# Finer dependency keys and two sets of merge-gate buffers in a hybrid S5 / RG-LRU encoder layer

**Profile.** One profiled execution on the slowest core, in us unless ns is written; L12 is line 12 of the kernel. 1 busy time (PEld: TensorE's weight loads), 2 busy tenths in 40 slices (PEclk: granted clock), 3 DMA queues, 4 the chain that ended last, 5 costly groups with the idle time before them and its releaser, 6 DMA issues.

```text
span 1639.4 us, 23654 instructions; the slowest of 8 cores (1624.4 to 1639.4 us)
## 1 busy us (share of the span) xinstructions
PE 852.0 (52%) x6136; PEld 542.9 (33%) x6136; DVE 601.5 (37%) x1444; ACT 626.6 (38%) x1214; POOL 531.4 (32%) x1094
## 2 busy tenths in 40 slices
PE   0000916615953795279437934773575368546613
PEld 0000902312541354046314621361245234424513
DVE  0029432531363244334423541364136313633421
ACT  0000122552446244634443544256335623463441
POOL 4001004145233413442245233522523351435240
PEclk9999998655786687568757875786578656866756
DMA  9996011311432152235122502351144214314412
GB/s 113 114 129 90 1 64 46 103 31 45 128 121 71 46 168 67 70 88 154 51 69 86 167 27 69 99 165 38 50 120 142 69 33 119 128 58 128 141 41 82
DMA packets 102452, 144.66 MB, mean 88 GB/s; under 512 B 45808, under 2 KB 46320, under 8 KB 101552
## 3 DMA queue, kind: packets, MB, share of 16 engines
q1 hardware_dynamic: 79728, 124.17, 24.6%
q0 software_dynamic: 22592, 18.98, 9.3%
HBM read 146.68 MB, written 19.30 MB: 101 GB/s over the span
## 4 chain that ended last, share of the span: by engine, by line
PE 39%; DVE 14%; ACT 10%; issue 9%; SPq 9%; POOL 7%; another core or an unknown queue 6%; DMA 5%; DVEq 1%; ACTq 0%; POOLq 0%
PE psb L364 38%; SPq L367 9%; ACT arena L355 7%; DVE arena L336 6%; DVE arena L345 4%; POOL arena L367 3%; DMA arena<-w_in_bf 3%; POOL arena L336 2%; ACT L355 2%; DMA arena<-x_all 2%; POOL arena L361 2%; DVE arena L758 1%; PE psb L687 1%; DVE arena L342 1%
## 5 line engine op out<-in xcount | busy, mean ns | idle before, releaser
L364 PE MATMUL psb<-arena 128*128 128x256 bf16 (+2 forms) x3008 | 577.0, 362 | 321.6 <-DVE arena L336 170.9
L364 PEld LDWEIGHTS psb<-arena 128*128 128x128 bf16 (+1 forms) x3008 | 328.2, 123 | 555.4 <-issue 504.9
L367 POOL DMA_DIRECT2D arena<-arena x576 | 282.1, 498 | 167.9 <-ACT arena L359 123.4
L355 ACT ACT_TABLE_LOAD x167 | 214.3, 1283 | 195.2 <-PE psb L364 102.2
L355 ACT ACTIVATE arena<-psb 128x256 bf16<-128x256 f32 (+1 forms) x288 | 100.9, 367 | 280.4 <-PE psb L364 204.7
L345 DVE SCALAR_TENSOR_TENSOR arena<-arena,psb 128x256 f32<-128x256 bf16 (+3 forms) x252 | 95.8, 396 | 250.0 <-PE psb L364 131.4
L336 POOL TENSOR_TENSOR arena<-arena 128x256 bf16<-128x256 f32 (+5 forms) x198 | 137.7, 698 | 146.3 <-DVE arena L345 96.9
L336 DVE TENSOR_TENSOR arena<-arena 128x256 f32<-128x256 f32 (+7 forms) x161 | 96.7, 608 | 210.2 <-ACT arena L355 150.9
L687 PE MATMUL psb<-identb,arena 128*128 128x128 bf16 (+1 forms) x136 | 16.8, 302 | 223.8 <-DVE arena L340 223.8
L355 ACT ACTIVATE arena<-arena 128x256 f32<-128x256 f32 (+6 forms) x146 | 74.0, 508 | 124.0 <-DVE arena L336 94.0
L361 POOL COPY hst<-arena 128x1 f32<-128x1 f32 (+1 forms) x72 | 13.6, 189 | 307.1 <-DVE arena L758 253.2
(11 more groups left out here) (80 smaller groups left out, 892.5 us busy)
## 6 DMA issues: line engine op xcount, KB each, us to landing
arena<-w_in_bf SPq DMA_DIRECT2D x360, 256.0 KB, 3.1
arena<-x_all SPq DMA_DIRECT2D x32, 512.0 KB, 4.6
w_in_bf<-w_in_h POOLq DMA_DIRECT2D x40, 256.0 KB, 47.7
arena<-arena SPq DMA_DIRECT2D x512, 4.0 KB, 1.8
arena<-arena POOLq DMA_DIRECT2D x512, 4.0 KB, 1.6
y_all<-arena SPq DMA_DIRECT2D x16, 512.0 KB, 2.8
w_pb<-w_pb_h POOLq DMA_DIRECT2D x8, 256.0 KB, 4.9
w_out<-w_out_h POOLq DMA_DIRECT2D x8, 256.0 KB, 5.0
```

The costliest lines, as they stand in the source:

```text
L355: P.op("act", lambda g: g.activation(out=out, in_=a, func=func, **kw), reads=R, writes=W)
L364: P.op("pe", lambda g: g.matmul(out, lhsT=lhsT, rhs=rhs, start=start, stop=stop), reads=R, writes=W)
L367: P.dma(e, lambda g: g.dma_start(out=out, in_=in_), reads=R, writes=W, group=group, pool=pool, notick=notick, sem_group=sem_group)
```

**Starting point.**

| what | value |
|---|---|
| time, median of 2 runs | 1644.67 us (1643.41 to 1645.94) |
| time of the profiled execution | 1640.98 us |
| span of the profiled core (slowest) | 1639.4 us |
| PE busy | 852.0 us (52%) |
| ACT busy | 626.6 us (38%) |
| DVE busy | 601.5 us (37%) |
| POOL busy | 531.4 us (32%) |
| share of the chain that ended last: PE, DVE, ACT, SP queue | 39%, 14%, 10%, 9% |
| mean granted TensorE clock of this core | 0.735 of full speed |

**Task.**

```python
h = rmsnorm(x, ln_g)
proj = h @ w_in                                   # D=1024 -> 5120 columns
u_a, z_a, u_b, z_b, g_a, g_b = split(proj)        # 512, 512, 1024, 1024, 1024, 1024
y_a, s5_new = s5_mixer(u_a, ...)                  # complex diagonal SSM
y_a = gelu(y_a); y_a = y_a * sigmoid(y_a @ w_glu + b_glu)
p_a = (y_a * silu(z_a)) @ w_pa
xc, conv_new = causal_conv(u_b, ...)              # width 4
y_b, lru_new = rglru(xc, ...)
p_b = (y_b * silu(z_b)) @ w_pb
m = sigmoid(g_a) * p_a + sigmoid(g_b) * p_b
out = x + m @ w_out
y = rmsnorm(out, final_gain)
```

**Patch.** The key of hT is split by chunk k and token block; the keys of uaT, sza and mT are split by chunk. The tiles sga, sgb, ma and mb of the merge exist twice and alternate by chunk, and ma and mb are bfloat16 where they were float32. The arena grows by 256 words. The order of the instructions on each engine is that of before.

```diff
     hst = sb("hst", [128, 8, 5])
     halo = sb("halo", [128, 8, 5, 3])
     s5st = sb("s5st", [128, 2, 16, 5])
-    arena = sb("arena", [128, 27904])
+    arena = sb("arena", [128, 28160])
     psb = [nc.alloc_psum_tensor(f"psb{i}", [128, 512], F32).ap() for i in range(8)]
     psrr = [0]
 
...
         yaT = A.take("yaT", [128, 4 * NTP], BF16)
         ygzs = [A.take(f"ygz{i}", [128, 4, NTP], BF16) for i in range(2)]
         gsg = A.take("gsg", [128, NTP], BF16); gtm = A.take("gtm", [128, NTP], BF16)
-        sga = A.take("sga", [128, NTP], BF16); sgb = A.take("sgb", [128, NTP], BF16)
-        ma = A.take("ma", [128, NTP]); mb = A.take("mb", [128, NTP])
+        sgas = [A.take(f"sga{i}", [128, NTP], BF16) for i in range(2)]
+        sgbs = [A.take(f"sgb{i}", [128, NTP], BF16) for i in range(2)]
+        mas = [A.take(f"ma{i}", [128, NTP], BF16) for i in range(2)]
+        mbs = [A.take(f"mb{i}", [128, NTP], BF16) for i in range(2)]
         mT = A.take("mT", [128, 8, NTP], BF16)
         NW, PREF = 6, 4
         SQRT_POOL = int(os.environ.get("KSQRT_POOL", 0))
...
                     o = out.rearrange("p (t c) -> p t c", t=8)
                 else:
                     o = out
-                mm(o, w[:, k, :], rhs, k == 0, k == 7, [wk, hk], [pk])
+                mm(o, w[:, k, :], rhs, k == 0, k == 7, [wk, f"{hk}_{k}_0", f"{hk}_{k}_1"], [pk])
             return out, pk
 
         def make_tile(tidx, tok0, NT, nseg, L, s0):
...
                         P.op("pe", lambda g, k=k, n=nr_, x_b=x_b, psv=psv: g.transpose(out=psv[:, k, 0:n], in_=x_b[0:n, k * 128:(k + 1) * 128], identity=identb[0:n, 0:n]),
                              reads=[xbk, "identb"], writes=[pk])
                     for k in range(8):
-                        act(hT[:, k, sbi * 128:sbi * 128 + nr_], psv[:, k, 0:nr_], AF.Copy, [pk, "fvec"], [hk],
+                        act(hT[:, k, sbi * 128:sbi * 128 + nr_], psv[:, k, 0:nr_], AF.Copy, [pk, "fvec"], [f"{hk}_{k}_{sbi}"],
                             scale=fvec[:, FV_LNG + k:FV_LNG + k + 1])
             front.append([stageA])
 
             def f_ua():
                 for i in range(4):
                     o, pk = win_chunk(i, NT, True, hT, hk)
-                    cp("act", uaV[:, :, i, :], o.rearrange("p (t c) -> p t c", t=8), [pk], ["uaT"])
+                    cp("act", uaV[:, :, i, :], o.rearrange("p (t c) -> p t c", t=8), [pk], [f"uaT{i}"])
             front.append([f_ua, lambda: shuf_in(0)])
 
             def f_za():
                 for i in range(4):
                     o, pk = win_chunk(4 + i, NT, True, hT, hk)
-                    act(sza[:, i, 0:NT], o, AF.Tanh, [pk], ["sza"], scale=0.5)
-                    stt(sza[:, i, 0:NT], sza[:, i, 0:NT], 1.0, o, ALU.add, ALU.mult, ["sza", pk], ["sza"])
+                    act(sza[:, i, 0:NT], o, AF.Tanh, [pk], [f"sza{i}"], scale=0.5)
+                    stt(sza[:, i, 0:NT], sza[:, i, 0:NT], 1.0, o, ALU.add, ALU.mult, [f"sza{i}", pk], [f"sza{i}"])
 
 
             def shuf_in(part):
                 for g8 in (2 * part, 2 * part + 1):
                     for tl in range(8):
                         dma("sp" if (g8 + tl) % 2 == 0 else "pool", U8V[16 * tl:16 * tl + 16, g8, :, :], uaV[16 * g8:16 * g8 + 16, tl, :, :],
-                            ["uaT"], ["U8"], group=("u8", tidx), sem_group="u8")
+                            ["uaT0", "uaT1", "uaT2", "uaT3"], ["U8"], group=("u8", tidx), sem_group="u8")
 
             def vw(ap, off=0):
                 return ap[:, off:off + nseg * L].rearrange("p (s l) -> p s l", l=L)
...
                     for k in range(4):
                         mm(ps[:, 0:NT].rearrange("p (t c) -> p t c", t=8), w_glu[:, k, n * 128:(n + 1) * 128], yaV[:, :, k, :], k == 0, k == 3, ["w_glu", "yaT"], [pk])
                     act(gsg[:, 0:NT], ps[:, 0:NT], AF.Tanh, [pk, "hv"], ["gsg"], bias=hv[:, 24 + n:25 + n], scale=0.5)
-                    tt("pool", gtm[:, 0:NT].rearrange("p (t c) -> p t c", t=8), yaV[:, :, n, :], sza[:, n, 0:NT].rearrange("p (t c) -> p t c", t=8), ALU.mult, ["yaT", "sza"], ["gtm"])
+                    tt("pool", gtm[:, 0:NT].rearrange("p (t c) -> p t c", t=8), yaV[:, :, n, :], sza[:, n, 0:NT].rearrange("p (t c) -> p t c", t=8), ALU.mult, ["yaT", f"sza{n}"], ["gtm"])
                     stt(ygz[:, n, 0:NT], gsg[:, 0:NT], 1.0, gtm[:, 0:NT], ALU.add, ALU.mult, ["gsg", "gtm"], [ygk])
 
             def sc_d():
...
                         nr_ = min(128, NT - sbi * 128)
                         r0 = tok0 + sbi * 128
                         dma("sp", xr[sbi % 2][0:nr_, :], x_all[r0:r0 + nr_, :], [], [f"xr{sbi % 2}"], pool="spx")
+                sga, sgb, ma, mb = sgas[c % 2], sgbs[c % 2], mas[c % 2], mbs[c % 2]
+                ksa, ksb, kma, kmb = f"sga{c % 2}", f"sgb{c % 2}", f"ma{c % 2}", f"mb{c % 2}"
                 oga, pga = win_chunk(24 + c, NT, False, hT, hk)
-                act(sga[:, 0:NT], oga, AF.Tanh, [pga], ["sga"], scale=0.5)
+                act(sga[:, 0:NT], oga, AF.Tanh, [pga], [ksa], scale=0.5)
                 ogb, pgb = win_chunk(32 + c, NT, False, hT, hk)
-                act(sgb[:, 0:NT], ogb, AF.Tanh, [pgb], ["sgb"], scale=0.5)
+                act(sgb[:, 0:NT], ogb, AF.Tanh, [pgb], [ksb], scale=0.5)
                 ppa, pka = nextps()
                 for k in range(4):
                     mm(ppa[:, 0:NT], w_pa[:, k, c * 128:(c + 1) * 128], ygz[:, k, 0:NT], k == 0, k == 3, ["w_pa", ygk], [pka])
...
                     mm(ppb[:, 0:NT], w_pb[:, k, c * 128:(c + 1) * 128], yb[:, k, 0:NT], k == 0, k == 7, ["w_pb", ybk], [pkb])
                 pa_nat = ppa[:, 0:NT].rearrange("p (t c) -> p c t", t=8)
                 stt(ma[:, 0:NT].rearrange("p (c t) -> p c t", t=8), sga[:, 0:NT].rearrange("p (c t) -> p c t", t=8), 1.0, pa_nat,
-                    ALU.add, ALU.mult, [pka, "sga"], ["ma"])
-                stt(mb[:, 0:NT], sgb[:, 0:NT], 1.0, ppb[:, 0:NT], ALU.add, ALU.mult, [pkb, "sgb"], ["mb"])
-                tt("pool", mT[:, c, 0:NT], ma[:, 0:NT], mb[:, 0:NT], ALU.add, ["ma", "mb"], ["mT"])
+                    ALU.add, ALU.mult, [pka, ksa], [kma])
+                stt(mb[:, 0:NT], sgb[:, 0:NT], 1.0, ppb[:, 0:NT], ALU.add, ALU.mult, [pkb, ksb], [kmb])
+                tt("pool", mT[:, c, 0:NT], ma[:, 0:NT], mb[:, 0:NT], ALU.add, [kma, kmb], [f"mT{c}"])
             for c in range(0, 8, 2):
                 back.append(lambda c=c: (merge(c), merge(c + 1)))
 
...
                 for hf in range(2):
                     ps, pk = nextps()
                     for k in range(8):
-                        mm(ps[0:nr_, :], mT[:, k, sbi * 128:sbi * 128 + nr_], w_out[:, k, hf * 512:(hf + 1) * 512], k == 0, k == 7, ["mT", "w_out"], [pk])
+                        mm(ps[0:nr_, :], mT[:, k, sbi * 128:sbi * 128 + nr_], w_out[:, k, hf * 512:(hf + 1) * 512], k == 0, k == 7, [f"mT{k}", "w_out"], [pk])
                     tt("dve", x_r[0:nr_, hf * 512:(hf + 1) * 512], ps[0:nr_, :], x_r[0:nr_, hf * 512:(hf + 1) * 512], ALU.add, [pk, xrk], [xrk])
                 act(junkB[0:nr_, :], x_r[0:nr_, :], AF.Square, [xrk], ["junkB", "statB"], accum=statB[0:nr_, 0:1])
                 act(statB[0:nr_, 1:2], statB[0:nr_, 0:1], AF.Sqrt, ["statB"], ["statB"], bias=1e-6, scale=1.0 / D)
```

**Effect.** Faster: a run takes 3.4% less time than it did.

The kernel after takes 1586.77 us (median of 11 runs, 1584.1 to 1599.79) beside 1643.55 us before (10 runs, 1638.73 to 1654.42). The ratio is 0.9655, 95% interval 0.9635 to 0.9675: 3.45% faster, or 57 us. That is outside the range that was forecast, by 1.2 us at its lower end. In the slowest run of the kernel after the cores of one die showed a granted clock of 0.71 beside 0.74 on the others; the ratios leave such runs out.

The account below looks back on a forecast made before the run. A tile was taken as bound by one serial chain (load x, norm, transposes, copies into hT, first projection, shuffles); 5.0 us a prompt tile, 40 us for eight, plus about 3 us for the sample tile, gave 1603 us, range 1588 to 1624.

Parts of the forecast that it names:

- The copies and the first projection: Copies into hT and first projection leave the serial chain: 5.0 us a prompt tile, 40 for eight, about 3 sample tile.
- Copies that need not wait follow after 0.2 us: Copies into hT, starting 0.46 us apart under one key, would follow each other after about 0.2 us once free.
- The first block: First block of copies into hT: the next norm on ACT, queued behind them, comes 7 x 0.26 = 1.8 us earlier.
- The first matmul starts 3.2 us earlier: First projection: its first matmul needs only the second block's first copy, not the eighth, so starts 3.2 us earlier.
- All that follows: The shuffles wait for the first projection and should move along with everything behind them.
- The doubled merge tiles bring nothing: Merges run inside 33.35 us of unbroken PE work, so doubled gate tiles bring nothing that can be counted.
- The output projection's wait for mT: Output projection waited for mT only 1.2 us in all, so its split key brings nothing that can be counted.
- The rival, a lost clock behind an earlier start: Earlier matmuls leave PE at low clock through the stage behind the first projection, some 7 us a tile: about 1660 us; chance 0.05.

**Why the prediction had the copies right and the time too high.**

- **The copies and the first projection (forecast: 5.0 us a prompt tile, 43 us in all): right.** Over all cores the two stages lost 1.56 + 3.22 = 4.78 us a tile. With the key of hT split and nothing else changed, the kernel took 1601.27 us beside 1640.81, ratio 0.9777 (0.9742 to 0.9811): 37 us by the ratio, 40 by the medians. This is the main cause of the outcome: 2.2 of its 3.45%.
- **Copies that need not wait follow after 0.2 us (forecast): nearly.** Eight take 2.18 us and the last itself 0.38, so they start (2.18 - 0.38) / 7 = 0.26 us apart, where it was 0.46 before. The first block gained 1.56 us, not 1.8. With the copies freed of each other but the projection still waiting for all sixteen, the kernel took 1616.96 us beside 1643.86: of the 4.78 us a tile, 1.56 + (4.84 - 3.43) = 2.97 us come from an engine that no longer waits for itself, and the other 1.81 us from the matmul that starts at the first copy. In the records the own wait looks small, 0.08 us between a copy's end and the next start; what it costs is the overlap of two copies, 0.20 us a copy. The Trainium skill, "Perfetto Trace Analysis", section "DVE / Act Engine Instruction", states that the recorded time runs until the write is acknowledged, whereas the next instruction may begin to fetch once the one before has finished executing. The 2.18 us for eight copies that take 0.38 us each agree with it.
- **The first matmul starts 3.2 us earlier (forecast): exact.** From the second transposes to it the time fell from 4.84 to 1.62 us. All that follows moved along, as forecast.
- **The doubled merge tiles bring nothing, since the merges run inside unbroken PE work (forecast): this step failed.** It is true of the first half of the merges and was carried over to the rest. Behind that stretch the last two chunks of the merge follow the S5 scan on DVE, and there DVE, not PE, ends last. Between the products of these chunks DVE waited 0.97 us for the GpSimd add that still read the single ma and mb, before it could go on to the next RG-LRU chunk (trace of before). With the merge tiles doubled and nothing else the kernel took 1629.42 us beside 1640.81, ratio 0.9937 (0.9914 to 0.9960): 10 us that the forecast had at zero. The stretch from the last matmul with w_pb to the first with w_out took 22.08 us a prompt tile in place of 23.41, and 8 x 1.33 us make up these 10 us. The waits of PE could not show it: at this place they name GpSimd (8.23 us before, 7.12 us after), not what made GpSimd late.
- **Which of the doubled tiles counts** could not be read from the length of the waits. ACT stood 8.87 us for the single sga; with sga and sgb doubled alone this wait was gone and the time was that of before, ratio 1.0003 (0.9992 to 1.0014). With ma and mb alone it was 0.9961 (0.9947 to 0.9976). ACT's wait was slack behind the shorter wait of DVE. With ma and mb doubled alone the 0.97 us of DVE gave back 0.73 us a tile. One pair of chunks earlier DVE stood 2.37 us for the same kind of add; that gave back at most 0.34 us, for PE was unbroken there and went from the w_pb matmuls of chunk 5 to those of chunk 6 in 5.02 us with single and with double products.
- **The output projection's wait for mT (forecast: 1.2 us in all, nothing to count): nearly.** With the split key of hT, the doubled merge tiles and single keys for uaT, sza and mT the ratio was 0.9676 (0.9659 to 0.9693), that of the full change 0.9655 (0.9635 to 0.9675), so a difference is not clear of noise. In the traces the wait of 1.23 us for the last add in the sample tile is gone in the full change, and the prompt tiles are 0.22 us shorter between w_pb and w_out, some 3 us in all. Which of the three keys brings the latter is open.
- **The rival, a lost clock behind an earlier start: did not come.** The low clock was to stay through the stage behind the first projection. PE's granted clock in that stage was 0.73 in one tile before and 0.78 in the same stage after; in the first projection it was 0.50 (1.2 GHz) in both, in the merges 0.80 and 0.79. These are the window of the stage behind the projection before, then those of the projection and of that stage after (columns: us, busy us and count of PE, PEld, DVE, ACT, POOL, then granted clock, DMA share, GB/s):

```profile
708.00:734.00 26.00, 15.75 (x92) 11.14 (x90) 12.23 (x30) 10.63 (x21) 19.60 (x42) 0.73 0.27 71
```

```profile
674.50:689.50 15.00, 14.44 (x32) 4.08 (x33) 0.00 (x0) 3.30 (x11) 3.08 (x7) 0.50 0.16 37
690.00:717.00 27.00, 13.18 (x93) 9.92 (x92) 12.16 (x30) 10.66 (x21) 20.09 (x42) 0.78 0.27 71
```

**What to carry to other kernels.**

A dependency key should be no coarser than what one instruction writes: with one key for a whole tile, an engine waits for its own last write and its reader for the last writer, and here the first of these two cost more (2.97 of 4.78 us a tile). Judge a buffer by every stretch in which it is used, not by the one where PE is unbroken, and follow the engine that ends last there. Of two waits at one place the longer need not be the one that pays: 8.87 us of ACT were worth nothing, 0.97 us of DVE a measurable gain, and 2.37 us of DVE beside unbroken PE work at most half as much.

**What the hardware showed beyond expectation.**

- A wait of ACT for its own instruction cost more than the gap that the records show: 0.08 us of gap, 0.20 us a copy.
- The first projection kept the low clock (0.50) for its whole 15 us of unbroken matmuls, in both kernels, after a stretch in which PE had been nearly idle (in the trace of before 2.16 us busy of 25); starting it 3.2 us earlier changed neither its clock nor its 14.64 us.
- Those 32 matmuls read their moving operand in steps of eight elements and took 14.64 / 32 = 0.46 us each. In the kernel after, sixteen matmuls of the same 128x256 form with a contiguous read, at 1448.63 us, took 3.57 us in all, 0.22 us each, also at a granted clock of 0.50. The clock is not what makes them slow. The next projection with such steps (f_za, 32 matmuls from 737.34 us in the trace of before) was granted 1.00 from 738.3 to 742.0 us and 0.50 from 743.0 to 751.0 us, in unbroken work, and its matmuls started 0.45 us apart in both parts:

```profile
737.77 4.70 PE L364 MATMUL psb<-arena 128*128 128x256 bf16 x10
...
742.75 8.77 PE L364 MATMUL psb<-arena 128*128 128x256 bf16 x19
```

The contiguous ones right behind started 0.21 us apart at 0.50, and those of the following merge 0.11 us apart at 1.00. That the step is the cause was not tried by a run, but a higher clock would by this not have shortened the first projection.
